# First transfers from two DMA queues: the rows of x issued by ScalarE, the weights by SyncE

### What does this kernel compute?

```python
h = rmsnorm(x, norm_g)
proj = h @ w_in
q, k, v, g_a, f_pre, cb, cc, ch, g_c = jnp.split(proj, SPLIT_POINTS, axis=-1)
q, k = rmsnorm(q, q_g), rmsnorm(k, k_g)             # per head
logf = jax.nn.log_sigmoid(f_pre + b_f)
att = fox_attention(q, k_all, v_all, c[:, p_len:], c, ...)   # softmax(q.k/sqrt(d) + c_t - c_s) v
u = cc * ch
z = cb * sum(conv_w[i] * u_pad[:, i:i + n] for i in range(CONV_W))
mix = concat([rmsnorm(att, att_g) * silu(g_a), rmsnorm(z, conv_g) * silu(g_c)])
out = x + mix @ w_out
```

### Which lines change?

The four loads of the first two tiles of x move from SyncE's queue to ScalarE's own, at the head of ScalarE's program. Block 0 of the weights is loaded in two pieces, the first 320 columns with a semaphore of their own. In SyncE's order the remaining weight blocks move ahead of the own rows (`xo`), the token rows of tile 0 (`xt`) and the constants; ScalarE's and VectorE's programs follow this order, the own-row sum is taken after block 5 and not after block 3, and TensorE runs 14 dummy matmuls at the start, not 12.

```diff
-WARM = 12
+WARM = 14
@@ SyncE
-            def load_x_part(p, k0, k1, loaded):
-                sp.dma_start(x_raw(p)[:, k0:k1, :], x_tiles[TILES[p]][:, k0:k1, :]).then_inc(loaded, 16)
-
-            def load_w(k):
+            def load_w(k, c0=0, c1=KVF):
                 if k >= RAW:
                     sp.wait_ge(w_low_made, k - RAW + 1)
-                sp.dma_start(w_raw[:, k % RAW, :], w_kvf[:, k, :]).then_inc(raw_loaded[k % RAW], 16)
+                sp.dma_start(w_raw[:, k % RAW, c0:c1], w_kvf[:, k, c0:c1]).then_inc(raw_loaded[k % RAW] if c1 == KVF else w_first_loaded, 16)
@@
             sp.dma_start(small_f[:, :], small).then_inc(small_loaded, 16)
-            load_w(0)
-            load_x_part(0, 0, XK, x_first_loaded[0])
-            load_x_part(1, 0, XK, x_first_loaded[1])
+            load_w(0, 0, W_FIRST)
+            load_w(0, W_FIRST, KVF)
             load_w(1)
-            load_x_part(0, XK, KD, x_loaded[0])
             load_w(2)
-            load_x_part(1, XK, KD, x_loaded[1])
             load_w(3)
+            load_w(4)
+            load_w(5)
             sp.dma_start(xo[:, :, :], x_own).then_inc(xo_loaded, 16)
-            load_w(4)
+            load_w(6)
+            load_w(7)
+            load_xt(0)
             sp.dma_start(squares_f[:, :], squares).then_inc(consts_loaded, 16)
             sp.dma_start(masks_f[:, :], masks).then_inc(consts_loaded, 16)
-            load_w(5)
-            load_xt(0)
-            load_w(6)
-            load_w(7)
             load_block(0)
@@ ScalarE
             def w_high(k, c0=0, c1=KVF):
-                act.wait_ge(raw_loaded[k % RAW], 16 * (k // RAW + 1))
+                if c1 == KVF:
+                    act.wait_ge(raw_loaded[k % RAW], 16 * (k // RAW + 1))
+                else:
+                    act.wait_ge(w_first_loaded, 16)
@@
+            def load_x_part(p, k0, k1, loaded):
+                act.dma_start(x_raw(p)[:, k0:k1, :], x_tiles[TILES[p]][:, k0:k1, :]).then_inc(loaded, 16)
+
+            load_x_part(0, 0, XK, x_first_loaded[0])
+            load_x_part(1, 0, XK, x_first_loaded[1])
+            load_x_part(0, XK, KD, x_loaded[0])
+            load_x_part(1, XK, KD, x_loaded[1])
             act.wait_ge(consts_made, 1)
@@
-            w_high(3)
+            for k in range(3, KD - 1):
+                w_high(k)
             act.wait_ge(xo_loaded, 16)
             act.activation(own_sq, xo[:, :, :], ACT.Square).then_inc(own_squared, 1)
-            w_high(4)
-            w_high(5)
+            w_high(KD - 1)
+            tok(0)
             act.wait_ge(own_summed, 1)
             act.activation(r_own[:, :], ps[:, 6, 0:OC], ACT.Sqrt, ...).then_inc(own_rooted, 1)
-            tok(0)
-            for k in range(6, KD):
-                w_high(k)
             tok(1)
@@ VectorE
-            for k in range(4, 6):
+            for k in range(4, KD):
                 w_lower(k)
+            tok(0)
             dve.wait_ge(own_rooted, 1)
             link(dve.reciprocal(r_own[:, :], r_own[:, :]))
-            own_norm(0, 3)
-            w_lower(6)
-            own_norm(3, KD)
-            w_lower(7)
-            tok(0)
+            own_norm()
             tok(1)
@@ TensorE
-                if k == 3:
+                if k == 5:
                     pe.wait_ge(own_folded, 3)
                     pe.matmul(ps[:, 6, 0:OC], ones_f[:, :], own_sq[:, 0, :], start=True, stop=True).then_inc(own_summed, 1)
```

More of the change, by code:

```diff
@@ L223, in build @@
         x_loaded = [sem("x_loaded_0"), sem("x_loaded_1")]
+        w_first_loaded = sem("w_first_loaded")
         xt_loaded = sem("xt_loaded")
@@ L900, in take_block, with own_norm @@
                     dve.wait_ge(block_taken, b + 1)
-            def own_norm(k0, k1):
-                for k in range(k0, k1):
+            def own_norm():
+                for k in range(KD):
                     ins = dve.scalar_tensor_tensor(out=ho[:, k, :], in0=xo[:, k, :], scalar=gx[:, k:k + 1], in1=r_own[:, :],
                                                    op0=ALU.mult, op1=ALU.mult)
-                if k1 == KD:
-                    ins.then_inc(own_normed, 1)
+                ins.then_inc(own_normed, 1)
             def q_norm():
```

### Where does the old version spend its time?

How to read it: one execution, slowest core, us unless ns; L and a number is a source line. 1 busy time by engine, 2 the same in 40 slices (tenths; PEclk the granted TensorE clock), 3 DMA queues, 4 the chain that set the end, 5 groups by cost and what they waited for, 6 DMA issues and landing times.

```text
span 236.2 us, 3819 instructions; the slowest of 8 cores (228.5 to 236.2 us)
## 1 busy us (share of the span) xinstructions
PE 218.8 (93%) x1521; PEld 205.5 (87%) x1521; DVE 119.1 (50%) x280; ACT 93.6 (40%) x181; POOL 13.4 (6%) x29
## 2 busy tenths in 40 slices
PE   8499899999999999999999999997578789999994
PEld 8398899999999999999999999995146578889994
DVE  0374847367331696423435402146256997675243
ACT  2464628576333322363322323066224244333310
POOL 3004100000000000000000020030000000001014
PEclk9889999999999999999999999999659999999999
DMA  5999864899986063456263222239998000100002
GB/s 102 289 286 303 249 224 71 340 244 371 288 287 192 3 210 107 142 208 200 39 232 111 93 87 73 76 91 271 306 341 284 3 0 0 56 36 0 0 3 97
DMA packets 12946, 37.27 MB, mean 158 GB/s; under 512 B 1728, under 2 KB 3904, under 8 KB 12800
## 3 DMA queue, kind: packets, MB, share of 16 engines
q1 hardware_dynamic: 12928, 37.02, 49.9%
HBM read 35.65 MB, written 1.37 MB: 157 GB/s over the span
## 4 chain that ended last, share of the span: by engine, by line
PE 63%; DMA 19%; DVE 9%; ACT 4%; issue 2%; POOL 2%; SPq 1%; POOLq 0%; ACTq 0%
PE ps L1215 13%; PE ps L1158 9%; PE ps L1160 9%; PE ps L1159 9%; DMA xr<-in_x_tiles 6%; PE ps L1422 6%; PE ps L1407 6%; DMA ckt<-in_cached_kt 5%; DMA xt<-in_x_rows 4%; DMA xo<-in_x_own 4%; PE ps L1371 2%; PE ps L1324 2%; POOL scratch L776 2%; PE ps L1355 1%; PE ps L1357 1%
## 5 line engine op out<-in xcount | busy, mean ns | idle before, releaser
L1158 PE MATMUL ps<-w_hi,xh 128*128 128x320 f32 (+1 forms) x192 | 64.0, 333 | 3.5 <-DVE xh L816 2.9
L1159 PE MATMUL ps<-w_lo,xh 128*128 128x320 f32 (+1 forms) x192 | 61.9, 323 | 0.0
L1160 PE MATMUL ps<-w_hi,xh 128*128 128x320 f32 (+1 forms) x192 | 61.9, 322 | 0.0
L1158 PEld LDWEIGHTS ps<-w_hi,xh 128*128 128x128 f32 x192 | 36.6, 191 | 4.2 <-issue 3.2
L1159 PEld LDWEIGHTS ps<-w_lo,xh 128*128 128x128 f32 x192 | 36.7, 191 | 0.0
L1160 PEld LDWEIGHTS ps<-w_hi,xh 128*128 128x128 f32 x192 | 36.6, 191 | 0.0
L1215 PE MATMUL ps<-ho,ring 128*128 128x138 f32 (+1 forms) x240 | 30.4, 281 | 0.0
L1215 PEld LDWEIGHTS ps<-ho,ring 128*128 128x128 f32 x240 | 29.6, 190 | 0.0
L1215 PE MATMUL ps<-ho,w_raw 128*128 128x138 f32 (+1 forms) x144 | 18.5, 282 | 0.0
L821 DVE SCALAR_TENSOR_TENSOR w_lo<-w_raw,small_f,w_hi 128x1032 fp32r<-128x1032 f32 (+2 forms) x9 | 10.6, 1175 | 15.3 <-ACT w_hi L523 15.2
L1215 PEld LDWEIGHTS ps<-ho,w_raw 128*128 128x128 f32 x144 | 18.0, 190 | 0.0
(11 more groups left out here) (197 smaller groups left out, 300.5 us busy)
## 6 DMA issues: line engine op xcount, KB each, us to landing
ring<-in_w_blocks SPq DMA_DIRECT2D x20, 512.0 KB, 5.6
w_raw<-in_w_blocks SPq DMA_DIRECT2D x12, 512.0 KB, 4.5
w_raw<-in_w_kvf SPq DMA_DIRECT2D x8, 516.0 KB, 7.4
xt<-in_x_rows SPq DMA_DIRECT2D x8, 512.0 KB, 5.2
xr<-in_x_tiles SPq DMA_DIRECT2D x6, 512.0 KB, 5.2
ckt<-in_cached_kt SPq DMA_DIRECT2D x2, 1024.0 KB, 10.8
cv<-in_cached_v SPq DMA_DIRECT2D x1, 2048.0 KB, 19.1
xr<-in_x_tiles SPq DMA_DIRECT2D x2, 384.0 KB, 9.1
```

Source lines behind the costliest of these rows:

```text
L1158: pe.matmul(out, a_hi, b_hi_, start=first, stop=False)
L1159: pe.matmul(out, a_hi, b_lo_, start=False, stop=False)
L1160: return pe.matmul(out, a_lo, b_hi_, start=False, stop=last)
```

### What were the times without the change?

| | before |
|---|---|
| time, median of 3 | 237.09 us (237.01 to 237.87) |
| profiled execution, its own time | 238.07 us |
| its span on the slowest core (core 6) | 236.2 us |
| spans of the 8 cores | 228.5, 234.6, 233.3, 236.2, 235.1, 228.6, 236.2, 228.6 us |
| TensorE busy | 218.8 us (93%) |
| VectorE busy | 119.1 us (50%) |
| ScalarE busy | 93.6 us (40%) |
| moved by DMA | 37.27 MB, mean 158 GB/s |

### What was predicted before the run?

TensorE was taken to wait for the first transfers, then run with hardly a gap to about 155 us. 2.0 us of gain less 0.2 for slips: 237.1 - 1.8 = 235.3 us, range 233.0 to 237.4 us.

### Faster or slower?

Slower: a run takes 2.6% more time than it did.

| | before | after |
|---|---|---|
| time | 237.09 us (237.01 to 237.87) | 242.89 and 244.06 us |
| ratio, after to before | | 1.0259 (95% interval 1.0183 to 1.0335) |
| profiled execution, its own time | 238.07 us | 244.06 us |
| its span on the slowest core | 236.2 us (core 6) | 242.3 us (core 4) |
| spans of the 8 cores | 228.5, 234.6, 233.3, 236.2, 235.1, 228.6, 236.2, 228.6 | 241.3, 232.6, 242.0, 231.7, 242.3, 234.3, 241.1, 230.2 |

The change makes the kernel 2.6% slower, about 6.1 us. In some executions the cores of one half of the chip are granted a lower clock and take longer, whatever the kernel; every time and ratio in this document is of the other executions.

A forecast was written before the change was run, and what follows sets the result against it.

The forecast's parts named there:

- the start: First matmul on core 6 at about 7 us, some 3 us earlier; worth at most 2.0 us if weight block 1 comes no earlier.
- the token rows: Tile 0's follow all weights, tile 1's wait for them; 2.4 us of slack before ScalarE's chain limits; 0.2 us allowed for slips.
- its other outcome: Token rows land 4 us later, behind the weights; TensorE stalls 1.6 us net of slack, about 238.7 us; chance of slower 0.12.
- the norm of the own rows: With token rows 4 us later, this norm and the transposes stall TensorE by 4.0 - 2.4 = 1.6 us.

### Why was the prediction wrong?

The prediction was 1.8 us faster, 235.3 us; the kernel became 6.1 us slower (ratio 1.0259, 1.0183 to 1.0335).

**The main cause is the new order; the second queue has the smaller part.** The square of the core's own rows was put behind weight block 6 in ScalarE's program, and TensorE's sum over it only two blocks later. On the slowest core the own rows had landed at 17.71 + 8.1 = 25.8 us (issue and time to landing), but ScalarE, which works in the order of its program, waited for block 6 until 28.08 us and squared them at 29.14 us, not at 19.10 us as before. GpSimd folded them until 34.1 us, TensorE stood from 30.8 us for 3.33 us, and then ran 5.90 us at a granted clock of 0.51 (1.2 GHz), in which one weight block took 5.3 us and not 2.8 us. Its next stage, the own blocks, began 6.9 us later than before: 3.0 us are the longer wait (3.33 against 0.32 us), 2.5 us the half clock, and 1.3 us had been lost at the start. The Trainium skill, "TensorE: Matmul & The Clock Gate", What's actually happening, says that the clock follows how busy TensorE has lately been; the trace agrees on this core, at 1.00 before the 3.33 us wait and 0.51 after it.

With the new order alone, x still in SyncE's queue, the waits were there (0.85 to 2.73 us) and the kernel was slower, ratio 1.009 (1.003 to 1.0149), on a chip with a lower clock (0.81 from 30 to 36 us). With the second queue alone, on the same chip, there was no such wait, but the kernel was about 1.4 us slower too (244.53 and 244.94 us against 242.15 to 244.09 us). The whole change was not run on that chip, so how its 6.1 us divide between order and queue is read from the trace and not measured.

**The step that failed: the own-row sum was put at nothing, without a reason.** The prediction priced the start and the token rows, and in its other outcome the norm of the own rows; the later square, and TensorE's wait for the sum over it, are in none of its terms. Yet the trace of the kernel before showed that TensorE's only wait between 11.2 and 36 us was this very sum, 0.32 us at 24.15 us on the slowest core: a place with no slack there. The cost could be had from rows of before. ScalarE made block 6's high part from 26.57 to 27.72 us; square (1.14 us) and fold (3.70 us) behind it end at about 32.7 us with the short gaps between them. TensorE came to the sum at 24.15 - 0.32 = 23.83 us; two blocks more at 2.82 us each (15.18 to 18.00 us is one) make 29.5 us. The wait is 3.2 us by this estimate; 3.33 us were measured. Both ends came 1.3 to 1.4 us later than estimated (34.1 and 30.8 us), so that their difference held.

**The second step that failed: an earlier start worth up to 2.0 us.** The prediction put the first matmul at 7 us, because small pieces stood first in both queues, and took it that the second weight block would be ready no later than before. On the slowest core that block's low part was ready at 15.23 us, not at 13.14 us, and TensorE began it at 16.51 us, not at 15.18 us: 1.3 us lost, where 2.0 us were to be won. The first matmul did not come earlier either: on the slowest core it came at 10.22 us (9.96 us before), and what the next matmuls need, the rest of block 0, at 10.51 us; the whole block had come by 7.52 us before. On five other cores the first matmul did come at about 7 us, and TensorE then waited 3.3 to 4.4 us for the rest of the block. ScalarE's queue held all of x's first two tiles, 1,024 KB, and 768 KB of that, not needed before block 2, went along with the weights from the beginning. With those rows issued later (and the own rows squared early in both kernels), the second group of matmuls moved from 11.8 to 13.7 us to 10.5 to 12.3 us. The Trainium skill, "DMA: Bandwidth & Descriptors", Issuing engines are not separate DMA queues, says that transfers issued by different engines share the same 16 transfer engines and interleave, so that a second queue saves only issue time. The trace agrees: from 9 to 12 us the slowest core moved 363 GB/s with two queues and 370 GB/s with one; and it adds that the order of arrival is given up, since the rest of block 0 came at 10.51 us where the whole block had come by 7.52 us. No run with the second queue was faster than the kernel before.

**The part that was right: the token rows.** The prediction named them as the strongest way to the other side: 4 us later, 1.6 us lost, 238.7 us. They were 4.2 us later (37.89 against 33.66 us). On the slowest core of the changed kernel this costs nothing that shows, because TensorE is late from the own-row sum anyway. It shows when the sum is repaired. With the own rows squared ahead of block 6, on a chip where the kernel before took 238.53 us and the changed one 244.85 us, the kernel took 242.18 us: the wait at the sum fell from 3.84 to 0.73 us and the lower clock behind it went, 5.4 us on TensorE's line, but by the ratios (1.0239 and 1.0154) only 2.0 of 5.7 us of time came back. TensorE then waited 0.9, 0.9 and 1.0 us further on, and the chain of waits led from there to tile 1's token rows, issued at 34.02 us. With x's later rows issued later as well, TensorE began the own blocks as early as in the kernel before (36.0 to 36.8 us on the late cores, 35.6 to 36.6 us before), and the kernel still took 241.96 us: its loss of 3.2 us arose behind that point, where TensorE waited 2.2 us on the slowest core and 3.0 us on the next, after a wait of 1.0 us for the own-row norm. The norm and the transposes are the two places that the prediction named in its other outcome. That a better place for the token rows brings the rest back is not shown: the run that moved them was 0.8% above the kernel before, on a chip with a lower clock (0.93), and on another such chip these waits were absent even without the move.

**Why everything behind the weights came late.** SyncE issues in order, and each weight block waits for one of three raw buffers. Before, the own rows, the constants and the token rows stood between the weights and were sent while SyncE would else have waited: the transfer engines were busy 1.02 and 0.97 of the time from 15 to 18 and 18 to 21 us. After, with little but weights in that place, 0.69 and 0.54, about 0.9 MB in these 6 us and not 1.75 MB. The same bytes had to be sent later.

### What carries over to other kernels?

When a load or an operation is moved behind others in an engine's program, look for every consumer of its result and price its new time against when that consumer comes to it; a wait of even 0.3 us in the trace before marks a place without slack. Keep loads that wait for nothing between loads that wait for a buffer; without them the transfer engines here fell to 0.54 of their time. And when a wait is removed and less comes back than it lasted, read the chain again: here 5.4 us were won on TensorE and 2.0 us came back, because a second late chain lay behind the first.

### What did the runs show of the hardware?

A wait of TensorE can cost nearly twice its length, since the clock that it is granted can halve behind it: 0.51 for 5.90 us behind the 3.33 us wait in the first trace of the changed kernel, 0.56 for 6.00 us behind 3.84 us in the second. How much it costs differs from core to core and not by the length alone: in the first of these traces a wait of 4.05 us on core 0 was followed by 0.71 for 5.90 us and one of 2.59 us on core 5 by 1.00, while in the second one of 2.34 us on core 3 was followed by 0.77 for 7.50 us. The 0.73 us wait of the kernel that squared the own rows ahead of block 6 left the clock at 1.00.

Of each two neighbouring cores one was served faster at the start. In the second trace of the kernel before, cores 0 to 7 moved 150, 191, 141, 188, 174, 188, 182 and 158 GB/s in their first 10 us, and in each pair the one that moved less ended last (235.2 against 228.6 us for cores 0 and 1). The metric is set by the slower ones, so a start that is earlier on the faster cores alone is worth nothing.

The Trainium skill, "HBM Reference", Specifications (TRN2), says that the two cores of a pair share the bandwidth of their memory; that neighbouring cores were served this unevenly at the start is what the runs add.

The kernel before took 237.1 and 238.5 us in two sets of runs and 243.4 and 243.5 us in two others. From 45 to 155 us the granted clock was 1.00 on every core in the traces of the first two and 0.92 to 0.95 on some cores in those of the last two.
